# Softmax attentions with the values as the weights, and the inverse of a delta rule with keys and queries in one product

### Which function is being tuned?

```python
    def block(args):
        qn, qr, start = args
        s = jnp.einsum('bqhd,bkhd->bhqk', qn, k_nope) + jnp.einsum('bqhd,bkd->bhqk', qr, k_rope)
        s = s.astype(jnp.float32) * scale
        qpos = start + jnp.arange(Q_BLOCK)
        causal = key_pos[None, :] <= qpos[:, None]
        p = jax.nn.softmax(jnp.where(causal, s, neg), axis=-1).astype(v.dtype)
        return jnp.einsum('bhqk,bkhd->bqhd', p, v)
```

```python
def gated_deltanet(q, k, v, z, a, b_logit, conv_w, a_log, dt_bias, norm_w):
    '''Chunked gated delta rule.
    S_t = exp(g_t) (I - beta_t k_t k_t^T) S_{t-1} + beta_t k_t v_t^T
    o_t = S_t^T q_t
    Then a gated RMSNorm with silu(z).'''
    bsz, t, _ = q.shape
    H, D, C = N_GDN, HEAD_DIM, GDN_CHUNK
    n = t // C
    f32 = jnp.float32
    qkv = jax.nn.silu(causal_dwconv(jnp.concatenate([q, k, v], axis=-1), conv_w))
    q, k, v = jnp.split(qkv, 3, axis=-1)
    to_chunks = lambda u_: u_.astype(f32).reshape(bsz, n, C, H, D).transpose(0, 3, 1, 2, 4)
    q = l2norm(to_chunks(q)) * D ** -0.5
    k = l2norm(to_chunks(k))
    v = to_chunks(v)
    beta = jax.nn.sigmoid(b_logit.astype(f32)).reshape(bsz, n, C, H).transpose(0, 3, 1, 2)
    g = -jnp.exp(a_log.astype(f32)) * jax.nn.softplus(a.astype(f32) + dt_bias.astype(f32))
    g = jnp.cumsum(g.reshape(bsz, n, C, H).transpose(0, 3, 1, 2), axis=-1)
    idx = jnp.arange(C)
    incl = idx[:, None] >= idx[None, :]
    strict = idx[:, None] > idx[None, :]
    decay = jnp.exp(jnp.where(incl, g[..., :, None] - g[..., None, :], -jnp.inf))
    k_beta = k * beta[..., None]
    lower = jnp.where(strict, jnp.einsum('bhncd,bhnsd->bhncs', k_beta, k) * decay, 0.0)
    rhs = jnp.concatenate([v * beta[..., None], k_beta * jnp.exp(g)[..., None]], axis=-1)
    sol = lax.linalg.triangular_solve(lower, rhs, left_side=True, lower=True, unit_diagonal=True)
    u, w = jnp.split(sol, 2, axis=-1)
    attn = jnp.einsum('bhncd,bhnsd->bhncs', q, k) * decay

    def step(state, xs):
        q_i, k_i, u_i, w_i, g_i, a_i = xs
        v_new = u_i - jnp.einsum('bhcd,bhde->bhce', w_i, state)
        o_i = (jnp.einsum('bhcd,bhde->bhce', q_i * jnp.exp(g_i)[..., None], state)
               + jnp.einsum('bhcs,bhse->bhce', a_i, v_new))
        g_last = g_i[..., -1:]
        state = (state * jnp.exp(g_last)[..., None]
                 + jnp.einsum('bhcd,bhce->bhde', k_i * jnp.exp(g_last - g_i)[..., None], v_new))
        return state, o_i

    xs = tuple(jnp.moveaxis(t_, 2, 0) for t_ in (q, k, u, w, g, attn))
    _, o = lax.scan(step, jnp.zeros((bsz, H, D, D), f32), xs)
    o = o.transpose(1, 0, 3, 2, 4).reshape(bsz, t, H, D)
    o = rmsnorm_2(o, norm_w) * jax.nn.silu(z.astype(f32).reshape(bsz, t, H, D))
    return o.reshape(bsz, t, D_GDN).astype(z.dtype)
```

### What does the change do?

In `softmax_attention` the tiles of a head are taken last to first. The product with the values is turned round: for each block j of 128 keys, the values are the weights and the turned probabilities of all the queries from block j on (128 to 512 columns) are the moving operand, and each product adds into one bank that holds the output transposed. The weights are 128 columns wide: the 64 of the head's values and 64 zeros beside them, so that two heads, a pair, add into the two halves of the partitions of the one bank 6. GpSimd places the zeros (in nsa it first moves the values) at the start of the stage. When a pair is complete, VectorE copies the bank to SBUF, TensorE turns it back in four transposes into bank 7, and VectorE scales it for both heads at once. The turned probabilities of the last tile are copied out by VectorE, the others by ScalarE as before. In mla the causal mask is now added by TensorE, as a product of a rounded identity with a rounded mask, as dsa and nsa had it before; VectorE no longer adds it. In nsa the heads are paired across the two groups of keys, and the rounded queries are made in that order.

In `delta_inverse` the mask on the decay rows is added by a product on TensorE in place of an addition on VectorE, the products of the keys with keys and with queries are one matmul of 256 columns for each tile in place of two of 128, and the turns of the last three heads stand inside the loop over the doublings in place of ahead of it.

The core of the diff:

```diff
+    units = [(h, t) for h in range(2 * len(pairs)) for t in reversed(range(TT))]
+    U, last = len(units), TT - 1
+    by_act = lambda u: sum(t < last for _, t in units[:u + 1])
+    begins = lambda u: 0 <= u < U and units[u][1] == last
+    ends_pair = lambda u: 0 <= u < U and units[u][0] % 2 == 1 and units[u][1] == 0
...
-        p, pT = sb("p", [P, 3, SEQ]), sb("pT", [P, 2, SEQ])
-        negmax, rsum, weight = sb("negmax", [P, 8]), sb("rsum", [P, 4, TT]), sb("weight", [P, 2, TT])
-        tmp = sb("o", [P, 2, TT, HD])
-        with c.stage(name, "scores", "maxed", "probs", "turned", "probsT", "outs", "kept", "step", "pool_step",
-                     "beside_done") as (
-                block, scores, maxed, probs, turned, probsT, outs, kept, step_sem, pool_step, beside_done):
-            if meanwhile is not None:
-                @block.gpsimd
-                def _(pool):
-                    meanwhile(pool, Steps(pool, pool_step))
+        p, pT = sb("p", [P, 3, SEQ]), sb("pT", [P, 2, TT, SEQ])
+        negmax, rsum, weight = sb("negmax", [P, 8]), sb("rsum", [P, 2, TT, 2]), sb("weight", [P, TT, 2])
...
+                    meanwhile(pool, step)
             @block.tensor
             def _(pe):
-                for i in range(U + 4):
+                for i in range(U + 6):
                     if i < U:
                         h, t = units[i]
                         nk = (t + 1) * P
                         if i >= 4:
-                        if t == 0 and ready is not None:
+                        if t == last and ready is not None:
                             ready(pe, beside_done, h)
-                        pairs, mask = heads[h].scores(t), heads[h].mask_products(t)
-                        for n, (q, k) in enumerate(pairs):
-                            ins = nc.tensor.matmul(c.ps[:, i % 4, 0:nk], q, k, start=(n == 0),
-                                                   stop=(n == len(pairs) - 1 and mask is None))
-                        if mask is not None:
-                            ins = nc.tensor.matmul(c.ps[:, i % 4, nk - mask[1].shape[1]:nk], mask[0], mask[1],
-                                                   start=False, stop=True)
-                        ins.then_inc(scores, 1)
+                        ident, mask = pairs[h // 2].mask(t)
+                        for n, (q, k) in enumerate(pairs[h // 2].scores(h % 2, t)):
+                            nc.tensor.matmul(c.ps[:, i % 4, 0:nk], q, k, start=(n == 0), stop=False)
+                        nc.tensor.matmul(c.ps[:, i % 4, nk - mask.shape[1]:nk], ident, mask,
+                                         start=False, stop=True).then_inc(scores, 1)
                     u = i - 2
                     if 0 <= u < U:
                         pe.wait_ge(probs, u + 1)
-                        if u >= 2:
-                            pe.wait_ge(probsT, u - 1)
+                        if begins(u - 2):
+                            pe.wait_ge(lastT, units[u - 2][0] + 1)
+                        elif u >= 2:
+                            pe.wait_ge(probsT, by_act(u - 2))
                         for j in range(units[u][1] + 1):
                             ins = nc.tensor.transpose(c.ps[:, 4 + u % 2, j * P:(j + 1) * P],
                                                       p[:, u % 3, j * P:(j + 1) * P], c.ident)
                         ins.then_inc(turned, 1)
                     u = i - 4
                     if 0 <= u < U:
-                        h, t = units[u]
-                        pe.wait_ge(probsT, u + 1)
-                        if t == 0 and h >= 2:
-                            pe.wait_ge(kept, h - 1)
-                        for j in range(t + 1):
-                            ins = nc.tensor.matmul(c.ps[:, 6 + h % 2, t * HD:(t + 1) * HD],
-                                                   pT[:, u % 2, j * P:(j + 1) * P], heads[h].values(j),
-                                                   start=(j == 0), stop=(j == t))
-                        ins.then_inc(outs, 1)
+                        h, j = units[u]
+                        if j < last:
+                            pe.wait_ge(probsT, by_act(u))
+                        else:
+                            pe.wait_ge(lastT, h + 1)
+                            if h == 0:
+                                pe.wait_ge(placed, 1)
+                            elif h % 2 == 0:
+                                pe.wait_ge(lifted, h // 2)
+                        ins = nc.tensor.matmul(c.ps[:, 6, j * P:], pairs[h // 2].values(h % 2, j),
+                                               pT[:, h % 2, j, j * P:], start=(h % 2 == 0 and j == last),
+                                               stop=(h % 2 == 1 and j == 0), skip_group_check=True)
+                        if j == 0:
+                            ins.then_inc(outs, 1)
+                    u = i - 6
+                    if ends_pair(u):
+                        n = units[u][0] // 2
+                        pe.wait_ge(lifted, n + 1)
+                        if n:
+                            pe.wait_ge(kept, n)
+                        for t in range(TT):
+                            ins = nc.tensor.transpose(c.ps[:, 7, t * P:(t + 1) * P], oT[:, t * P:(t + 1) * P], c.ident)
+                        ins.then_inc(returned, 1)
                 c.stay_busy(pe, 0, 8)
             @block.vector
             def _(dve):
                 step = Steps(dve, step_sem)
-                for i in range(U + 5):
+                for i in range(U + 7):
                     if i < U:
-                        h, t = units[i]
-                        nk, mask = (t + 1) * P, heads[h].masks(t)
+                        nk = (units[i][1] + 1) * P
                         dve.wait_ge(scores, i + 1)
-                        if mask is not None:
-                            s = c.ps[:, i % 4, nk - mask.shape[1]:nk]
-                            step(nc.vector.tensor_tensor(s, s, mask, ALU.add))
                         nc.vector.tensor_reduce(negmax[:, i % 8:i % 8 + 1], c.ps[:, i % 4, 0:nk],
                                                 AX.X, ALU.max, negate=True).then_inc(maxed, 1)
                         if beside is not None:
                             beside(dve, beside_done, i)
+                    u = i - 2
+                    if begins(u):
+                        h = units[u][0]
+                        dve.wait_ge(turned, u + 1)
+                        if h >= 2:
+                            dve.wait_ge(outs, h - 1)
+                        nc.vector.tensor_copy(kept_of(u), turned_of(u)).then_inc(lastT, 1)
                     u = i - 5
-                    if 0 <= u < U and units[u][1] == TT - 1:
-                        h = units[u][0]
-                        head, w = heads[h], weight[:, h % 2, :]
-                        wide = w.unsqueeze(2).broadcast_to([P, TT, HD])
-                        o = c.ps[:, 6 + h % 2, 0:TT * HD].rearrange("p (t d) -> p t d", t=TT)
-                        dve.wait_ge(outs, u + 1)
-                        step(nc.vector.reciprocal(w, rsum[:, h % 4, :]))
-                        if head.gate is None:
-                            nc.vector.tensor_tensor(head.out, o, wide, ALU.mult).then_inc(kept, 1)
+                    if ends_pair(u):
+                        n = units[u][0] // 2
+                        dve.wait_ge(outs, 2 * n + 2)
+                        if n:
+                            dve.wait_ge(returned, n)
+                        nc.vector.tensor_copy(oT[:], c.banks(6)).then_inc(lifted, 1)
+                    u = i - 6
+                    if ends_pair(u):
+                        n = units[u][0] // 2
+                        pair = pairs[n]
+                        o = c.banks(7).rearrange("p (t b d) -> p t b d", t=TT, b=2)
+                        dve.wait_ge(probs, u + 1)
+                        step(nc.vector.reciprocal(weight[:], rsum[:, n % 2]))
+                        if pair.gate is not None:
+                            step(nc.vector.tensor_tensor(weight[:], weight[:], pair.gate, ALU.mult))
+                        dve.wait_ge(returned, n + 1)
+                        if pair.gate is None:
+                            nc.vector.tensor_tensor(pair.out, o, wide, ALU.mult).then_inc(kept, 1)
                         else:
-                            step(nc.vector.tensor_tensor(w, w, head.gate, ALU.mult))
-                            step(nc.vector.tensor_tensor(tmp[:, h % 2], o, wide, ALU.mult))
-                            nc.vector.tensor_tensor(head.out, head.out, tmp[:, h % 2], ALU.add).then_inc(kept, 1)
+                            step(nc.vector.tensor_tensor(tmp[:], o, wide, ALU.mult))
+                            nc.vector.tensor_tensor(pair.out, pair.out, tmp[:], ALU.add).then_inc(kept, 1)
             @block.scalar
             def _(act):
-                for i in range(U + 3):
+                for i in range(U + 2):
                     if i < U:
```

(132 more changed lines are left out.)

40 lines of the change are left out of this document (12 added, 28 removed).

### What did one profiled run look like?

How to read it: one execution, slowest core, us unless ns; L and a number is a source line. 1 busy time by engine, 2 the same in 40 slices (tenths; PEclk the granted TensorE clock), 3 DMA queues, 4 the chain that set the end, 5 groups by cost and what they waited for, 6 DMA issues and landing times. The chain is left out here.

```text
span 3298.4 us, 48870 instructions
## 1 busy us (share of the span) xinstructions
PE 3144.2 (95%) x19216; PEld 2651.6 (80%) x19216; DVE 1812.1 (55%) x3220; ACT 1302.5 (39%) x2692; POOL 391.2 (12%) x374
## 2 busy tenths in 40 slices
PE   8999999999999999979999999999899999999996
PEld 6878788877878888868888878888788878788885
DVE  4875443425865424337566457474475565574744
ACT  4454432334354413233374333233443653332324
POOL 1031000001040000001213302010004034010100
PEclk9999999999999999989999999999999999999998
DMA  4111222212202222132100122222222000222230
GB/s 169 55 52 39 90 91 101 90 69 91 74 1 77 90 99 93 51 105 104 65 1 2 40 83 99 91 101 87 73 99 85 1 2 28 83 93 93 93 110 35
DMA packets 37342, 239.55 MB, mean 73 GB/s; under 512 B 4464, under 2 KB 5232, under 8 KB 15088
## 3 DMA queue, kind: packets, MB, share of 16 engines
q1 hardware_dynamic: 36528, 234.21, 20.1%
q10 hardware_dynamic: 576, 2.10, 0.2%
HBM read 234.19 MB, written 2.10 MB: 72 GB/s over the span
## 5 line engine op out<-in xcount | busy, mean ns | idle before, releaser
L265 PE MATMUL ps<-b_hl,bff_whl 128*128 128x512 f32 x704 | 274.1, 389 | 3.1 <-DVE b_hl L667 3.1
L267 PE MATMUL ps<-b_hl,bff_whl 128*128 128x512 f32 x704 | 273.9, 389 | 0.0
L266 PE MATMUL ps<-b_hl,bff_whl 128*128 128x512 f32 x704 | 273.9, 389 | 0.0
L248 DVE SCALAR_TENSOR_TENSOR bff_whl<-ring,b_cols,bff_whl 128x512 fp32r<-128x512 f32 (+1 forms) x224 | 153.2, 745 | 197.3 <-ACT bff_whl L235 197.1
L245 DVE TENSOR_TENSOR aff_whl<-ring,aff_whl 128x512 fp32r<-128x512 f32 x160 | 99.8, 685 | 222.8 <-ACT aff_whl L233 222.7
L235 ACT ACTIVATE bff_whl<-ring,b_cols 128x512 fp32r<-128x512 f32 (+1 forms) x224 | 136.6, 682 | 176.4 <-PE ps L267 176.4
L266 PE MATMUL ps<-aff_whl,a_u 128*128 128x512 f32 x512 | 204.3, 399 | 0.0
L265 PE MATMUL ps<-a_hl,aff_whl 128*128 128x512 f32 x512 | 199.5, 390 | 3.1 <-DVE a_hl L667 3.1
L265 PE MATMUL ps<-aff_whl,a_u 128*128 128x512 f32 x512 | 201.7, 394 | 0.0
L267 PE MATMUL ps<-aff_whl,a_u 128*128 128x512 f32 x512 | 200.7, 392 | 0.0
L267 PE MATMUL ps<-a_hl,aff_whl 128*128 128x512 f32 x512 | 199.2, 389 | 0.0
(11 more groups left out here) (524 smaller groups left out, 7746.5 us busy)
## 6 DMA issues: line engine op xcount, KB each, us to landing
ring<-in_a_w_ff SPq DMA_DIRECT2D x64, 1024.0 KB, 4.6
ring<-in_b_w_up SPq DMA_DIRECT2D x32, 1024.0 KB, 4.7
ring<-in_a_w_in SPq DMA_DIRECT2D x16, 1024.0 KB, 5.9
ring<-in_b_w_down SPq DMA_DIRECT2D x16, 1024.0 KB, 4.6
ring<-in_b_w_in_att SPq DMA_DIRECT2D x12, 1024.0 KB, 4.7
ring<-in_b_w_up SPq DMA_DIRECT2D x16, 768.0 KB, 4.0
ring<-in_b_w_in_conv SPq DMA_DIRECT2D x12, 768.0 KB, 4.2
ring<-in_a_w_out SPq DMA_DIRECT2D x8, 1024.0 KB, 4.8
```

Of the source, the lines that this page charges most:

```text
L248: self.c.nc.vector.scalar_tensor_tensor(out=self.part(j, 1, k), in0=src[:, k, :], scalar=g[:, row + k:row + k + 1], in1=self.part(j, 0, k) ...
L265: nc.tensor.matmul(bank, sh, mh, start=start, stop=False)
L266: nc.tensor.matmul(bank, sh, ml, start=False, stop=False)
L267: return nc.tensor.matmul(bank, sl, mh, start=False, stop=stop)
```

### How long did it take before?

| | |
|---|---|
| time, median of 3 runs | 3297.77 us (3294.56 to 4249.05) |
| profiled execution, its own time | 3300.15 us |
| span of the profiled execution | 3298.4 us |
| granted TensorE clock, mean over the span | 0.984 |
| PE (TensorE matmul) busy | 3144.2 us, 95% |
| PEld (weight load, beside the matmuls) busy | 2651.6 us, 80% |
| DVE (VectorE) busy | 1812.1 us, 55% |
| ACT (ScalarE) busy | 1302.5 us, 39% |
| POOL (GpSimd) busy | 391.2 us, 12% |
| stretch 204 to 262 us (mla of the first layer, and what follows it) | PE 53.46, DVE 36.14, ACT 35.64 of 58.00 us |
| stretch 277 to 305 us (dsa of the first layer) | PE 26.81, DVE 16.76, ACT 18.66 of 28.00 us |
| stretch 1646 to 1745 us (nsa of the third layer, and what follows it) | PE 93.97, DVE 66.05, ACT 70.18 of 99.00 us |
| stretch 1761 to 1790 us (first part of the delta rule's inverse) | PE 26.43, DVE 17.30, ACT 10.49 of 29.00 us |

### What did the forecast say?

TensorE was taken to bound the softmax attentions and the inverse's first loop. Turned product with turn back 31, mla mask 2, borders 25, stage ends 6, inverse -6 sum to 58 us; forecast 3350 us, 1.6% slower, range 3300 to 3385.

### What happened to the run time?

The kernel now needs 1.4% more time.

The changed kernel takes 3344.01 us (median of 3 runs, 3343.13 to 3344.17); the kernel before took 3297.77. The ratio is 1.0144, with a 95% interval of 1.0115 to 1.0174. One of the three runs of the kernel before was a slow one (4249.05 us) and is left out of the ratio; against the two fast ones, 3294.56 and 3297.77 us, the change costs 48 us. The profiled execution has a span of 3342.3 us at a mean granted clock of 0.983.

A forecast was written before the change was run, and what follows sets the result against it.

The forecast's parts named there:

- The wait at the borders: Softmax stages: TensorE arrives about 1.4 us before VectorE has copied bank 6 out, at 18 pair borders: 25 us.
- The product turned round: Softmax attentions, values as weights: four wide products take 2.4 us a head against 2.0, so 0.4 us more a head.
- The turn back: Softmax attentions: four transposes of 0.11 us turn a pair's output back, 0.24 us a head.
- The longer end of each stage: End of six softmax stages: the longer chain of copy, turn back and scale costs 1 us each, 6 us.
- The causal mask of mla on TensorE: In mla: mask on TensorE adds about 0.4 us a head, a 0.3 us gap is given back; 2 us in all.
- The inverse: delta_inverse: one 256-column product, less the mask product, and late turns ending a 2.2 us wait gain 3 us a layer, 6 in all.
- the strongest way to the other side: Softmax stages: border wait hides, turned products save 0.5 us a head, time 3280 us; chance of faster 0.03.
- gaps that the waits might hide: Softmax borders: some border waits may hide other small gaps, so the 58 us sum was lowered by 6.

### Why was the prediction right, and which of its steps missed?

The time was forecast at 3350 us and came out at 3344.0, 1.0144 times that of the kernel before, or 48 us more. The main cause of the loss is the border between two pairs of heads: both heads of a pair add into one PSUM bank, VectorE empties it only behind the row maximum of the next scores, and TensorE waits for it. With this one copy put ahead of the maximum, and all else as changed, the kernel took 3312.2 us: 32 of the 48 us came back. The border was forecast. The step that failed is the price of the product turned round, the second largest term of the sum, which cost nothing that can be read; that the total came out so near is in part luck.

**The wait at the borders, forecast at 18 borders times 1.4 us, 25 us: right.** The trace of the changed kernel has 25.1 us of idle TensorE ahead of the first product of a pair, ended each time by the copy out of the bank. The order of the steps on VectorE, and the durations of its maximum and copy (0.69 us each), were enough to see it. In detail, 14 of the waits were 1.25 us and 4 were 1.85 or 1.97, where VectorE had other work of 0.69 us between the maximum and the copy, which the forecast left out.

**The product turned round, forecast as 0.4 us dearer a head, 19 us over 48 heads: missed.** With the values as the weights there are 4 products of 128 to 512 columns in place of 10 of 64: twice the moving columns, 1280 for 640. In mla the four start 2.16 us apart in all, where the ten took 2.01, but in the kernel before the scores behind each group of short products took 0.06 us more than scores behind transposes (0.92 us for 0.86 at 512 columns), which makes the two about equal. Where the mask was TensorE's before and after, nothing is left to charge to the product. With the copy ahead of the maximum, two nsa heads took 10.86 us for 9.77. Of that 0.44 is the turn back, 0.30 and 0.40 are waits for a bank and for ScalarE, and the products come out 0.05 us cheaper. A dsa head took 5.18 us, its wait taken off, for 5.22. The forecast took its price from the score products, 0.92 us at 512 columns and 2.4 in sum (two of the four widths, 0.48 and 0.70 us, were not in the rows that it named); the products with the values cost 0.86 and 2.16. A pass of 64 columns had cost 0.10 us and one of 128 columns 0.11, so twice the columns went through in the same time.

In the Trainium skill, the page "TensorE: Matmul & The Clock Gate" gives for warm back-to-back matmuls, in the section "Wait — 56ns, not 53.3ns?", a distance of N divided by 2.4 GHz plus about 2.5 ns, 215.7 ns at 512 columns. The rounded products of 512 columns come near it: in the kernel before they start 0.23 us apart (305.14, 305.37, 305.60). Each of the two passes of an fp32 product took 0.43 us.

**The turn back, forecast at 0.24 us a head: right.** Four transposes take 0.44 us a pair, 10.6 us over 24 pairs. At 0.11 us each, which was the forecast's price, that is 0.22 us a head; 0.24 was a slip of the sum. With the transposes left out, the six softmax stages were 9.4 us shorter in sum.

**The longer end of each stage, forecast at 1 us, 6 in all: right.** TensorE waits 0.8 us for the last copy at the end of each of the six stages, 4.8 us.

**The causal mask of mla on TensorE, forecast at 0.4 us a head less a gap of 0.3, 2 us in all: missed by a few us.** The mask product costs about 0.06 us a tile, 0.25 a head, and takes the place of what the short products had held up the scores by. A head in the middle of the stage went from 5.64 to 5.70 us, 1 us over 16 heads. The gap in these heads was 0.1 us. Larger was what the forecast did not count, TensorE's waits for ScalarE before mla's transposes. By line and shape, the last figure is the idle time (before, then changed):

```profile
L2375 PE MATMUL ps<-const_a,mlap 128*128 128x128 f32 x160 | 28.7, 277 | 4.1 <-ACT mlapT L2441 3.8
L2386 PE MATMUL ps<-const_a,mlap 128*128 128x128 f32 x160 | 28.7, 277 | 0.6 <-ACT mlap L2468 0.6
```

They fell by 3.5 us, so mla gained where a loss was forecast. With the border wait removed, an mla stage with all its new work is only 0.5 us longer than before.

**The inverse, forecast to gain 3 us a layer: too much.** One product of 256 columns took 1.92 us a head where two of 128 took 1.98; the forecast had 0.4 us there. The mask product made the head of the first loop 0.17 us longer, 1 us a layer. The turns (transposes) of the last heads, moved behind the first loop, shortened the stretch from the last turns of the first loop to the first doubling from 4.6 to 1.6 us, and gave 1 us of that back inside the doublings, so that about 1 us a layer is left. Alone in the kernel before, the new inverse moved the time by 1 us, 3295.2 for 3296.2, with a ratio of 0.999 (0.998 to 1.0).

**What the forecast did not have.** One thing is the clock. TensorE's granted clock fell to half for a few microseconds behind three of the four long border waits (1.85 or 1.97 us), in the mla of the second layer and in both nsa stages, and behind none of the 14 of 1.25 us; a stretch of 8 us behind such a wait in nsa has a mean of 0.79. Each fall cost about 1.7 us. A stick-breaking stage ran at 0.97 against 1.00, 51.3 us long in place of 49.7. The two nsa stages as a whole were at 0.94 and 0.95 against 0.96 and 0.97 before; with the copy put ahead of the maximum they were at 0.97, and the stick-breaking stage at 1.00 again. That makes 6 to 7 us, and is how taking away 25 us of waits gave 32. It was seen in one profile of each kernel, and the runs do not show why one wait is followed by a fall and another is not. The other is small waits, in nsa before the transposes (3.8 us for 2.6 over both stages) and in dsa (2.1 for 1.3).

**Where the strongest way to the other side failed.** It had the border wait hidden because VectorE runs ahead. VectorE does run ahead, but that is what makes it wait: its program puts the next maximum first, and it stood idle for 1.0 us in front of the scores while the finished bank lay there. It also had the turned products save 0.5 us a head; the measured saving is at most 0.05.

The errors partly cancelled: the turned product was forecast 19 us too dear and mla 4 to 6 us too dear, the inverse 4 us too good, and the clock (6 to 7 us) and the small waits (2 us) were not counted, and the sum of 58 us had been lowered by 6 for gaps that the waits might hide. What remains of the loss without the border wait, 16 us or a ratio of 1.0043, is mostly the turn back, 10.6 us, and the ends of the stages, 4.8 us. The tiles taken last to first cost nothing: with that alone the kernel before took 3298.8 us, ratio 1.0003.

### What carries over to other kernels?

When two units of work add into one accumulator, look in the program of the engine that empties it for what stands ahead of the copy: an engine with time to spare still comes late if its next instruction waits for something newer. When a product is turned round, count what turns the output back and what the new accumulator makes others wait for; here they were most of the loss, and the product itself was even. A start-to-start distance charges a delay to the wrong product where two kinds alternate, so compare whole heads, in a stage where nothing else changed. Before calling a piece of work free because its removal leaves the time as it was, compare the granted clock of the stages behind it.

### What did the runs show of the hardware?

A product of 128 columns in rounded fp32 behind an fp32 product added 0.06 us, although its record lasts 0.31 to 0.63 us: scores of 512 columns behind a transpose took 0.92 us with it and 0.86 without. In the kernel before, scores behind fp32 products of 64 columns took the same 0.06 us more without it.

A pass of an fp32 product took 0.10 us with 64 moving columns, 0.11 with 128 and 0.43 with 512.

Two products that share their weights, 64 rows deep, gained 3% by becoming one (1.98 to 1.92 us for 1024 moving columns).

The granted clock went to half for short stretches in all of these kernels, and where it did so moved with small changes of the work ahead: without the turn back it fell in the stick-breaking stage of both last layers, where a product of 512 columns took 2.00 us for 1.05, and cost 5.4 us each time. The Trainium skill, on the page "TensorE: Matmul & The Clock Gate" in the section "What's actually happening", has the array at 1.2 GHz when idle and at 2.4 GHz when busy; the trace agrees with these two levels.
